# Recurrence gates of tiles 3 to 7 in chunks 2 to 4: three one-pass products in place of one fp32 product

### What is the reference?

```python
def _block_diag(x, w, b):
    xb = x.reshape(x.shape[:-1] + (N_LRU_BLOCKS, LRU_BLOCK))
    return jnp.einsum('...nc,ncd->...nd', xb, w).reshape(x.shape) + b

def _rg_lru(xc, h0, wr, br, wi, bi, lam):
    r = jax.nn.sigmoid(_block_diag(xf, wr, br))
    i = jax.nn.sigmoid(_block_diag(xf, wi, bi))
    log_a = -LRU_C * r * jax.nn.softplus(-lam)
    a = jnp.exp(log_a)
    b = jnp.sqrt(-jnp.expm1(2.0 * log_a)) * (i * xf)
    ...                                  # h = scan of a*h + b over the tokens

def _mixer_a(u, h0, conv_prev, w_in, cw, cb, wr, br, wi, bi, lam, w_out):
    xg = u @ w_in
    xb, gate = xg[..., :D_RNN], xg[..., D_RNN:]
    xc, conv_new = _causal_conv(xb, conv_prev, cw, cb)
    h, h_last = _rg_lru(xc, h0, wr, br, wi, bi, lam)
    y = (h * jax.nn.silu(gate)) @ w_out
```

### What does the change do?

For tiles 3 to 7 in chunks 2 to 4 the two fp32 gate products become six one-pass products of fp32r halves. ScalarE rounds the convolution's output to its high half, ahead of the previous tile's `decay_root`; GpSimd subtracts to get the low half; TensorE waits for that. The gate weights of these tiles are split once, near the end of chunk 1, on ScalarE and GpSimd. Tiles 0 to 2 and chunks 0 and 1 stay as they were.

```diff
--- before.py
+++ after.py
@@ -32,6 +32,7 @@
 CHUNK_BLOCKS = (4, 3, 3, 3, 3)
 CHUNKS = len(CHUNK_BLOCKS)
 SAMPLES = 1
+GATES_SPLIT, TILE_SPLIT = SAMPLES + 1, 3
 STOK = NSEQ * ST
 T0 = CHUNK_BLOCKS[0] * BLK
 T1 = CHUNK_BLOCKS[SAMPLES] * BLK + STOK
@@ -272,7 +273,12 @@
 
         KS = sb_at("ks", [2, NSEQ, SW], F32, ws_at)
         assert 8 * NSEQ * SW <= place[0] - ws_at
+        ri_at = place[0]
         WRI = sb("w_ri", [2 * KT, 128])
+
+        WRI_HI = sb_at("w_ri_hi", [2 * KT, 128], F32R, ws_at)
+        WRI_LO = sb_at("w_ri_lo", [2 * KT, 128], F32R, ri_at)
+        assert 1024 * KT <= 4 * STAGE * KT * 128
         Khi = sb("k_hi", [2, BLK + T0], F32R)
         Klo = sb("k_lo", [2, BLK + T0], F32R)
         V = sb("v", [1 + max(CHUNK_BLOCKS), NKV * HD])
@@ -309,6 +315,11 @@
 
         PT = sb_at("probs_t", [2, 2, 4 * BLK], F32, sq_at)
         assert 64 * BLK <= place[0] - sq_at
+        XH, XL = [], []
+        for i in range(2):
+            XH.append(sb_at(f"conv_hi{i}", [prompt_of(GATES_SPLIT)], F32R, sq_at + 8 * i * prompt_of(GATES_SPLIT)))
+            XL.append(sb_at(f"conv_lo{i}", [prompt_of(GATES_SPLIT)], F32R, sq_at + (8 * i + 4) * prompt_of(GATES_SPLIT)))
+        assert 16 * prompt_of(GATES_SPLIT) <= 12 * T0
         DIST = sb("dist", [3, BLK])
         OLD = sb("from_before", [BLK])
         OLD_T = sb("from_before_t", [BLK])
@@ -431,6 +442,10 @@
         h_new = {o: stage("h_" + o, KT) for o in ("in1", "fin")}
         y_fin = stage("y_fin", KT)
         xc_done = stage("xc_done", KT)
+        split_in = [int(g >= GATES_SPLIT) for g in range(CHUNKS)]
+        xc_hi = stage("xc_hi_done", [(KT - TILE_SPLIT) * f for f in split_in])
+        xc_lo = stage("xc_lo_done", [(KT - TILE_SPLIT) * f for f in split_in])
+        ri_hi, ri_lo = stage("w_ri_hi_done"), stage("w_ri_lo_done")
         ri_done = stage("ri_done", KT)
         ri_read = stage("ri_read", KT)
         decay_done = stage("decay_done", KT)
@@ -717,6 +732,16 @@
                 for c in range(NBLK):
 
                     kind, m = ORDER[c - 1] if c else ("-", 0)
+                    if g >= GATES_SPLIT and RI_BEFORE.get(c, 0) >= TILE_SPLIT:
+                        n = RI_BEFORE[c]
+                        pool.wait_ge(xc_hi.sem, xc_hi.at(g, n + 1 - TILE_SPLIT))
+                        nc.gpsimd.tensor_tensor(XL[n % 2][:], XC[:, n % 2, 0:prompt_of(g)], XH[n % 2][:].bitcast(F32),
+                                                ALU.subtract).then_inc(xc_lo.sem, 1)
+                    if kind == "z" and g + 1 == GATES_SPLIT and 1 <= m <= 2:
+                        part = slice(KT * (m - 1) + TILE_SPLIT, KT * m)
+                        pool.wait_ge(ri_hi.sem, m)
+                        nc.gpsimd.tensor_tensor(WRI_LO[:, part, :], WRI[:, part, :], WRI_HI[:, part, :].bitcast(F32),
+                                                ALU.subtract).then_inc(ri_lo.sem, 1)
                     if kind == "G":
                         y_value(g, "y0", m, m)
                         y_low(g, "y0", m, Blo, Bhi)
@@ -964,6 +989,13 @@
                     split_high(g, c + AHEAD)
                     if c in RI_BEFORE:
                         gates(g, RI_BEFORE[c])
+                    if g >= GATES_SPLIT and RI_BEFORE.get(c + 1, 0) >= TILE_SPLIT:
+                        n = RI_BEFORE[c + 1]
+                        act.wait_ge(xc_done.sem, xc_done.at(g, n + 1))
+                        nc.scalar.activation(XH[n % 2][:], XC[:, n % 2, 0:tp], ACT.Copy).then_inc(xc_hi.sem, 1)
+                    if kind == "z" and g + 1 == GATES_SPLIT and 1 <= m <= 2:
+                        part = slice(KT * (m - 1) + TILE_SPLIT, KT * m)
+                        nc.scalar.activation(WRI_HI[:, part, :], WRI[:, part, :], ACT.Copy).then_inc(ri_hi.sem, 1)
                     if c in RECUR_AT:
                         decay_root(g, RECUR_AT[c])
                     if c and ORDER[c - 1][0] == "G":
@@ -1450,9 +1482,18 @@
                     pe.wait_ge(root_done.sem, norms_to(g, N_FIN))
                 if n > 1:
                     pe.wait_ge(ri_read.sem, ri_read.at(g, n - 1))
+                split = g >= GATES_SPLIT and n >= TILE_SPLIT
+                if split:
+                    if n == TILE_SPLIT and g == GATES_SPLIT:
+                        pe.wait_ge(ri_lo.sem, 2)
+                    pe.wait_ge(xc_lo.sem, xc_lo.at(g, n + 1 - TILE_SPLIT))
                 for w in range(2):
-                    ins = nc.tensor.matmul(PSUM[:, 4 + 2 * (n % 2) + w, 0:fl], WRI[:, w * KT + n, :],
-                                           XC[:, n % 2, 0:fl], start=True, stop=True)
+                    out, wn = PSUM[:, 4 + 2 * (n % 2) + w, 0:fl], w * KT + n
+                    if not split:
+                        ins = nc.tensor.matmul(out, WRI[:, wn, :], XC[:, n % 2, 0:fl], start=True, stop=True)
+                        continue
+                    for k, (wr, xc) in enumerate(((WRI_HI, XH), (WRI_HI, XL), (WRI_LO, XH))):
+                        ins = nc.tensor.matmul(out, wr[:, wn, :], xc[n % 2][:], start=(k == 0), stop=(k == 2))
                 ins.then_inc(ri_done.sem, 1)
 
             def turn_values(g, t):
```

### What did one profiled run look like?

The page is one execution under the profiler, slowest core; times in us unless marked ns, Lnnn a source line. Parts: engine busy times, 40 slices in busy tenths (PEclk is TensorE's granted clock), DMA queues, the critical chain, the costliest instruction groups (busy, mean ns, idle before and its releaser), DMA issues.

```text
span 1919.5 us, 27509 instructions
## 1 busy us (share of the span) xinstructions
PE 1872.1 (98%) x10554; PEld 1711.2 (89%) x10554; DVE 1114.0 (58%) x1946; ACT 894.3 (47%) x1771; POOL 543.5 (28%) x547
## 2 busy tenths in 40 slices
PE   7989999999999999999999999999999999999997
PEld 5768887788989998899999989999998999999897
DVE  7975757657783427357743554693346469342734
ACT  6764435545573225346632344573225347432632
POOL 0121225733122123431211252122125222212531
PEclk9999999999999999999999999999999999999999
DMA  6667885377675764566767546776763676676365
GB/s 237 234 255 256 300 315 196 136 285 279 252 275 209 262 243 168 181 226 253 274 235 277 195 149 249 266 277 228 283 221 118 241 281 248 254 272 245 127 213 182
DMA packets 110481, 451.00 MB, mean 235 GB/s; under 512 B 14836, under 2 KB 55060, under 8 KB 66324
## 3 DMA queue, kind: packets, MB, share of 16 engines
q1 hardware_dynamic: 110352, 449.25, 65.0%
HBM read 362.69 MB, written 86.52 MB: 234 GB/s over the span
## 4 chain that ended last, share of the span: by engine, by line
PE 73%; DVE 13%; ACT 8%; DMA 3%; issue 2%; POOL 1%; SPq 0%; DVEq 0%; ACTq 0%
PE psum L1415 67%; ACT scores L875 2%; PE psum L1515 2%; DVE conv_out L1088 2%; DMA w_stage<-w_big 2%; PE psum L1483 2%; DVE gate_tanh L1140 1%; PE psum L1454 1%; DVE lru_or_o L1121 1%; PE psum L1497 1%; DVE resid L1157 1%; DVE gate_i L1105 1%; DVE inv_rms L1054 1%; PE psum L1427 1%; DMA w_split<-w_cache 1%
## 5 line engine op out<-in xcount | busy, mean ns | idle before, releaser
L1415 PE MATMUL psum<-b_hi,w_split 128*128 128x384 f32 (+2 forms) x2880 | 798.9, 352 | 6.2 <-POOL b_lo L676 3.4
L1415 PE MATMUL psum<-a_hi,w_split 128*128 128x384 f32 (+2 forms) x2560 | 722.4, 356 | 9.4 <-DVE a_lo L1048 6.9
L1415 PEld LDWEIGHTS psum<-b_hi,w_split 128*128 128x128 f32 x2880 | 529.8, 188 | 36.9 <-POOL b_lo L676 5.0
L1415 PEld LDWEIGHTS psum<-a_hi,w_split 128*128 128x128 f32 x2560 | 471.7, 188 | 43.4 <-issue 9.3
L1415 PE MATMUL psum<-b_lo,w_split 128*128 128x384 f32 (+2 forms) x1440 | 502.2, 349 | 0.0
L1415 PE MATMUL psum<-a_lo,w_split 128*128 128x384 f32 (+2 forms) x1280 | 446.7, 349 | 0.0
L655 POOL TENSOR_TENSOR square_sum<-square_sum,square 128x384 f32<-128x384 f32 (+2 forms) x139 | 154.2, 1109 | 541.9 <-ACT square L811 541.9
L1415 PEld LDWEIGHTS psum<-b_lo,w_split 128*128 128x128 f32 x1440 | 270.9, 188 | 11.8 <-issue 0.4
L1415 PEld LDWEIGHTS psum<-a_lo,w_split 128*128 128x128 f32 x1280 | 241.0, 188 | 18.2 <-issue 4.6
L811 ACT ACTIVATE square<-resid 128x384 f32<-128x384 f32 (+2 forms) x140 | 77.4, 553 | 265.2 <-DVE resid L1326 180.9
L665 POOL TENSOR_TENSOR gate_tanh<-gate_tanh,lru_or_o 128x384 f32<-128x384 f32 (+1 forms) x80 | 88.6, 1112 | 327.4 <-DVE gate_tanh L1140 326.9
(11 more groups left out here) (176 smaller groups left out, 2341.6 us busy)
## 6 DMA issues: line engine op xcount, KB each, us to landing
w_split<-w_cache SPq DMA_DIRECT2D x272, 1024.0 KB, 4.9
w_cache<-w_split SPq DMA_DIRECT2D x68, 1024.0 KB, 6.6
w_stage<-w_big SPq DMA_DIRECT2D x68, 512.0 KB, 5.5
w_split<-w_cache_small SPq DMA_DIRECT2D x64, 256.0 KB, 4.4
x_stage<-x SPq DMA_DIRECT2D x32, 192.0 KB, 5.5
resid<-x SPq DMA_DIRECT2D x4, 1536.0 KB, 10.5
y_out<-resid SPq DMA_DIRECT2D x3, 1536.0 KB, 10.3
w_cache_small<-w_split SPq DMA_DIRECT2D x16, 256.0 KB, 6.5
```

What stands on the lines that cost most here:

```text
L1415: ins = nc.tensor.matmul(bank(g, c), W[:, s, w, k, :], x[:, k, 0:tt], start=(k == 0 and n == 0), stop=(k == nk - 1 and n == 2))
```

### How long did it take before?

| | |
|---|---|
| time, median of 3 runs | 1922.39 us (1922.23 to 1924.47) |
| profiled execution: time, span | 1921.33 us, 1919.5 us |
| busy share of the span: PE, PEld | 98%, 89% |
| busy share of the span: DVE, ACT, POOL | 58%, 47%, 28% |
| chain that ended last, by engine | PE 73%, DVE 13%, ACT 8%, DMA 3% |
| granted TensorE clock, mean | 0.995 |

### What was expected?

TensorE was taken to bound the kernel, just caught up with VectorE at the gate products. Net waits of about 2.4 us a chunk, taken as 2.7 with the pushed root, gave 8 us over three: 1930.4 us, range 1924.0 to 1938.0.

### Did it help?

Slower: a run takes 0.91% more time than it did.

| | before | after |
|---|---|---|
| time, median | 1923.43 us (1922.23 to 1925.48) | 1940.9 us (1940.44 to 1942.25) |
| ratio, with its 95% interval | | 1.0091 (1.0076 to 1.0106) |
| profiled execution, span | 1919.5 us | 1939.3 us |

The change makes the kernel 17.5 us slower; 8 us were forecast, and the time lies above the forecast range.

A forecast was written before the change was run, and what follows sets the result against it.

The forecast's parts named there:

- No slack at the products: Gate products, chunk 2: TensorE already waited 0.34 us at tile 4; at tile 7 products start as the convolution ends.
- a chain of 1.8 us: Between convolution and gate products: rounding about 0.52 us, subtraction about 1.15 us, with hand-overs some 1.8 us.
- The clock behind a wait: TensorE behind its new waits: the prediction has no term for a lower granted clock.
- The saving of 5.8 us: Gate products: 1.41 us of fp32 becomes 1.02 us one-pass, 0.39 us a tile, 5.8 us over 15 tiles.
- The load on the other engines: ScalarE and VectorE: the rounding pushes the root and with it VectorE's scan, up to 2 us more a chunk.
- The pushed root: ScalarE: the rounding delays the root, which waited only for its input before; up to 2 us a chunk with VectorE's scan.
- The other side, 1916.6 us: Chunks 2 to 4: early gains pull convolutions forward, waits vanish, at most the whole 5.8 us saved; faster has chance 0.10.

The follow-up runs named there:

- the rounding alone: Changed kernel, TensorE not waiting for a tile's own halves, GpSimd's subtraction left out for tiles 4 to 7, ScalarE's rounding kept: 1929.16 us, ratio 1.0038.
- the subtraction alone: Changed kernel, TensorE not waiting for a tile's own halves, ScalarE's rounding left out for tiles 4 to 7, GpSimd's subtraction kept: 1927.6 us, ratio 1.0032.

### Why was the prediction right in its direction and wrong in its size?

The main cause of the 17.5 us: the change puts two operations on other engines, a rounding on ScalarE and a subtraction on GpSimd, between a tile's convolution and its gate products, at a place where TensorE had no slack. TensorE waits 14.4 us for the low halves in chunks 2 to 4 (0.3 us for the convolution before), loses 5.1 us more to a lower clock behind three of these waits, and the halves' work also holds up VectorE and ScalarE, which set the pace there. With the rounding and the subtraction left out for tiles 4 to 7 the kernel took 1924.2 us, ratio 1.0001: all of the loss lies in making the halves and waiting for them.

The forecast of 8 us was added up from waits of some 4.0 us a chunk, less 0.4 us at each of four tiles for the shorter products, and 0.3 us a chunk for the load on the other engines. Direction and cause were right; the sum left out the clock and took too much off for the products.

- **No slack at the products: right.** The prediction read that TensorE had just caught up with VectorE, that a chain of 1.8 us would be waited for at tiles 4 and 7 and only partly at 5, and that tile 6 would be covered. In chunk 2 the waits were 0.32 us (tile 3), 1.97 (4), 0.18 (5), none (6) and 2.07 (7); over the three chunks 4.5, 4.9 and 4.9 us, against some 4.0 forecast. Putting the rounding behind ScalarE's root of the tile before, which lengthens this chain, raised the time further, to 1946.4 us.
- **The clock behind a wait: this step failed most.** The sum had nothing for it. Three of the waits of about 2 us were followed by a drop of TensorE's granted clock from 2.4 to 1.2 GHz, 1.7 us lost each time, 5.1 us in all in the trace. With the waits at tiles 4 and 7 filled with products that nobody reads, the clock stayed up there and the kernel took 1935.4 us, 5.5 us less (4.4 us by the ratios).
- **The saving of 5.8 us: this step failed too.** The prediction took 0.39 us off for each of 15 tiles, from 1.41 us for two fp32 products, read at tile 7, just where TensorE had caught up, and 1.02 us for six one-pass products. In an unbroken stretch two fp32 products took 1.30 us, and the six took 1.11 us: 0.2 to 0.3 us a tile. With the waits kept and the fp32 products put back, chunk 3 from its first gate product to its last took 63.8 us against 62.7, with the clock at its upper level in both: about 1.1 us a chunk. In the time even that doesn't show: this kernel took 1938.8 us, not longer than the changed kernel's 1940.9; in its trace the clock fell once and not three times. With twelve of the tiles on one-pass products and no halves to make for them, the stretch of the gates was as long as before (175.9 against 176.1 us over three chunks), and TensorE waited 2.7 us ahead of the products, where it had waited 0.3. The prediction had itself said that TensorE had caught up with VectorE there; then much of what a shorter product saves goes into the next wait.
- **The load on the other engines: mis-sized.** The prediction named only the root that the rounding pushes back, up to 2 us a chunk, and took 0.3 of it. With TensorE's wait for a tile's own halves taken away the kernel still took 1931.3 us, ratio 1.0050. The pushed root is a part of that, some 3.3 us or 1.1 us a chunk: with the rounding behind the root the ratio was 1.0033, though the two intervals overlap. The rest is the halves' work wherever it stands: the rounding alone gives 1.0038, the subtraction alone 1.0032. Beside the subtraction VectorE's operations get longer: two that took 1.21 us took 1.83 us, and VectorE needed 7.1 us more in all for the same 1946 instructions. The rounding shows up mostly behind the gates, as 4.2 us of waiting for b_lo, the low half of the next large product's input; this wait fell to 1.6 us with the rounding behind the root. How the two halves share the loss is not settled: their intervals overlap, and they don't add up.
- **The other side, 1916.6 us:** not seen in any run. Even with no halves to make for tiles 4 to 7, the kernel is where it was before.

Taken by ratios, 0.41% (1.0091 less 1.0050, some 8 us) is TensorE's wait for a tile's own halves with the clock lost behind it, and 0.50% (some 9.6 us) the halves' work on ScalarE and GpSimd; each ratio is good to about 0.15%, their difference to about 0.2%.

### What carries over to other kernels?

Shortening an engine's work pays only where that engine is the late one: before counting a saving, look at what the engine waits for right before the work, and if it has just caught up with another engine, count little or nothing. A product in cheaper halves isn't free where the halves are made: price the chain from the producer through every added engine, and the time that the added work takes from the engines that set the pace, before the matmuls that it saves. Price a new wait on TensorE above its length, since the clock can drop behind it: here three of six waits of 1.7 to 2.1 us cost 1.7 us more.

### What did the runs show of the hardware?

- TensorE's granted clock fell to 1.2 GHz behind waits of 1.97, 2.07 and 2.07 us in stretches where it was otherwise busy all the time; behind another as long (2.09 us in chunk 3) it did not. Each drop cost 1.7 us. Length alone doesn't decide: with the fp32 products put back a wait of 1.85 us was followed by a drop, and with the rounding behind the root one of 2.67 us in chunk 2 was not.
- A subtraction on GpSimd and VectorE's operations with two inputs from SBUF lengthen each other: two `final` operations (the scaling of the previous chunk's output) took 1.83 us instead of 1.21 us beside a subtraction, which itself took 1.22 us where one of the same shape on GpSimd took 1.02 us before. The Trainium skill, page "SBUF — State Buffer", section "SBUF: two separate sides", says that the two engines share a pair of ports, which a GpSimd operation that reads SBUF or a VectorE operation with two SBUF inputs holds for its whole length. The trace agrees that they hold each other up, with 0.62 us on VectorE; that one stands still for all of the other's instruction is not shown here.
- Two fp32 gate products of 384 columns took 1.30 us on TensorE in an unbroken stretch and 1.41 us behind a short wait, the six one-pass products in their place 1.11 us.
